# A hybrid decoder layer: prompt values as three rounded products, a third of the convolution's taps on GpSimd, page groups turned together

## The chip, the cores and the metric

The kernel runs on the 8 cores of one Trainium2 chip. Each core runs the same program on its own rows, and the cores don't exchange anything. The metric is the device time of the slowest core in microseconds (us). TensorE multiplies matrices into PSUM banks of 128 x 512 f32 values; VectorE and ScalarE work on SBUF and PSUM; GpSimd works on SBUF; SyncE only issues transfers. Every engine takes its instructions in order, and semaphores tie the engines together.

## The reference, cut to what matters

One layer for a prompt of 2048 tokens and for 8 sequences with 4 new tokens each over 2048 cached ones, all in f32:

```python
h = rms_norm(x, p['norm_pre']); z = h @ p['w_in']
c_q, c_kv, k_r, u_pool, u_conv, gate = jnp.split(z, SPLIT_AT, axis=-1)
...
s = mla_scores(qa_b, qr_b, ckv, krope)                  # prompt: causal
p = jax.nn.softmax(s, axis=-1)
o_lat = jnp.einsum('bhqk,bkr->bqhr', p, ckv)            # "values": probabilities x latents
...
a = u_conv[..., :CONV_W] * jax.nn.sigmoid(u_conv[..., CONV_W:])
y_conv = conv_module(...)      # depthwise conv, 31 taps x 256 channels, LayerNorm, swish, pointwise
mixed = jnp.concatenate([o_att, y_pool, y_conv], axis=-1) * jax.nn.silu(gate)
out = rms_norm(mixed @ p['w_out'], p['norm_post'])
return (x + out, ...)
```

8 heads share one latent row of 128 values per key; a head's attention gives 128 latent values per query, which `w_uv` turns into the head's output.

## The kernel before, in words

Each core owns four strips of 64 prompt tokens (one in each quarter of 512 tokens, so that the causal work is even) and one of the 8 sequences; its own columns are 260 wide (`NO`). `stage1` computes the latents and rotary keys of all 2048 tokens on every core (`lat`, 16 tiles of 128 keys x 128; `latT`, the same turned and split). `stage1b` computes queries, the convolution's and pooling's inputs, the gates and the decode attention. `stage2` is the prompt's attention, with the convolution and the pooling beside it. `stage3` is the output projection, the norm and the stores.

An f32 operand is often split into a rounded half (type fp32r, one pass on TensorE) and the difference; `PASSES` names the three products hi x hi, lo x hi, hi x lo that stand for an f32 product. Weight slabs are split so by `split_slab`: ScalarE rounds (`Copy`), VectorE subtracts.

**stage1b** goes through a list of products, `extras`: `("g", n)` gate product n, `("dl", g)` and `("dk", g)` the transposes of the latents and rotary keys of page group g, `("ds", 0)` the decode scores, which need all four groups, `("s", n)` the first four prompt score units. TensorE takes it in this order, each product in the next of eight banks; ScalarE and VectorE take `taking`, nearly the same order. `taps_under` puts convolution taps (`conv_tap`, one VectorE instruction over 320 elements each, 62 in all) behind given products. GpSimd gathers the cached pages (`gather`) by indirect transfers: group 0 in stage1, groups 1 to 3 ahead of the query norm's root (line 849).

**stage2** works on 8 items (strip, half of the heads), two head pairs each. A pair's scores are one unit of 512 keys for each quarter up to the strip's own (1 to 4 units), in four banks `SB`; VectorE takes maxima, ScalarE exponentials into `prob`. A *fill* turns 2 key tiles x 2 pairs (four transposes, line 1301) into one of two banks `TB`; items have 2, 2, 4, 4, 6, 6, 8 and 8 fills, numbered 0 to 39. `take` copies the bank to `probT`, one of four places: even fills on ScalarE (line 1376), odd ones on VectorE (line 1428). `values` (line 1313) multiplies two tiles of `lat` with it into the bank `OB`.

The order is the list `steps`: `("S", n)` scores of pair n; `("T", i)` the first two fills of item i are turned; `("R", i)` its denominators; `("V", i, half)` its products, where behind the product of fill m fill m + 2 is turned. Every engine walks the same list. In a V step ScalarE does up to two takes, then the exponentials of one pair of the next item, then the other takes; VectorE does each take of its own and some taps behind it (`share`, 2 per fill from strip 1 on), at last the item's output. Fillers stand behind some V steps: the pooling's products, and in items 6 and 7 the convolution's LayerNorm (`MEAN`, `VAR`, `VROWS`) and pointwise products (`PW`, which need a Silu on ScalarE, line 1390). GpSimd computes the pooling sums, then waits for the variance.

**stage3** ends with four scalings of two blocks each on VectorE (line 1642), the residual's addition (two pairs on GpSimd, line 1663, two on VectorE, line 1645) and four stores from SyncE.

Of the kernel before, what the change touches and what calls it, by code (L numbers as in the profile page):

```python
# [26 lines left out]
P = 128  # L27
# [19 lines left out]
EARLY_EXPS, PROB_PAD = 2, 516  # L47
# [10 lines left out]
BANK = 512  # L58
# [7 lines left out]
TAPS = 2 * CONV_K  # L66

# [645 lines left out]
def stage1b(nc, a, k):  # L713
# [3 lines left out]
    with ctx:  # L717
# [47 lines left out]
        extras += [("dl", 2), ("dk", 2), ("g", 1), ("dl", 3), ("dk", 3), ("g", 2), ("ds", 0), ("dn", 0), ("g", 3), ("dm", 0), ("g", 4), ("g", 5)]  # L765
# [41 lines left out]
        with nc.Block() as block:  # L807
# [302 lines left out]
def stage2(nc, a, k):  # L1110
# [3 lines left out]
    with ctx:  # L1114
# [3 lines left out]
        def sem(name):  # L1118
# [6 lines left out]
        sb("pad", [P, PROB_PAD])  # L1125
        prob, probT = sb("prob", [P, 4, SEQ]), sb("probT", [P, 4, BANK])
# [3 lines left out]
        y, yc, ysq, ya = k["y"], sb("yc", [P, 2, NO]), sb("ysq", [P, 2, NO]), sb("ya", [P, 2, NO])  # L1130
        CUTS = spans(NO)
        ve, vr = sb("ve", [P, len(CUTS)]), sb("vr", [P, len(CUTS)])
        PL = SW + 16
        sA, sB, d = sb("sA", [P, 2, SEGS, PL]), sb("sB", [P, 2, SEGS, PL]), sb("d", [P, 2, SEGS, SW])

# [5 lines left out]
                                 "yc", "ysq", "ve", "vr", "yn", "ya", "pool", "d", "outs", "icnt", "mix_ld")}  # L1141
# [34 lines left out]
        SPLIT_AT = (("R", 4), ("R", 5), ("R", 6))  # L1176
        order = []
# [43 lines left out]
        def take(eng, copy, x, parity):  # L1221

            n = fill_no[x]
            if n % 2 != parity:
                return
            filled(eng, x)
            if n >= 4:

                eng.wait_ge(s["pv"], n - 3)
            copy(probT[:, n % 4, :], TB[parity][:, :]).then_inc(tb_free[parity], 1)  # L1230
# [5 lines left out]
        with nc.Block() as block:  # L1236
# [13 lines left out]
            def _(pool):  # L1250
# [24 lines left out]
                for c in range(2):  # L1275

                    step(pool.tensor_tensor(sA[:, c, :, 16:PL], sA[:, c, :, 16:PL], k["icnt"][:, c, :].rearrange("p (s n) -> p s n", s=SEGS), ALU.mult))
                    pool.tensor_tensor(d[:, c, :, :], sA[:, c, :, 16:PL], uT[:, c, :, HALO:SEG], ALU.subtract).then_inc(s["d"], 1)
                pool.wait_ge(s["ve"], 1)
# [3 lines left out]
            def _(pe):  # L1283
# [20 lines left out]
                def values(x):  # L1304
                    i, m = x
                    taken(pe, x)
                    if m == 0 and i:
# [22 lines left out]
                def filler(x):  # L1330
# [7 lines left out]
                    elif kind == "MEAN":  # L1338
                        pe.wait_ge(k["conv"], TAPS)
# [34 lines left out]
            def _(act):  # L1374
                def copy(dst, src):
                    return act.activation(dst, src, ACT.Copy)  # L1376
# [16 lines left out]
                for step in order:  # L1393
                    if step in SPLIT_AT:

                        split_slab(act, ws_sem, k, k["ws3"], None, S_OUT + SPLIT_AT.index(step), False, S_OUT)
                    if step == ("S", EARLY):
                        exps(2)
                        exps(3)
                    elif step[0] == "T":  # L1400
                        for x in fills_of(step[1])[:2]:
                            take(act, copy, x, 0)
                    elif step[0] == "V":
                        i, half = step[1:]
                        xs = turned(i, half)
                        for x in xs[:2]:
                            take(act, copy, x, 0)
                        if 0 < i < len(items) - 1:
                            exps(2 * (i + 1) + half)
                        for c, x in enumerate(xs[2:]):  # L1410
                            take(act, copy, x, 0)
# [14 lines left out]
            def _(dve):  # L1426
                def copy(dst, src):
                    return dve.tensor_copy(dst, src)  # L1428
# [3 lines left out]
                def run_taps(count):  # L1432
                    for m in range(ran[0], min(ran[0] + count, TAPS)):
# [34 lines left out]
                for step in order:  # L1468
# [3 lines left out]
                    if step[0] == "S":  # L1472
                        maxima(step[1])
                    elif step[0] == "T":
                        denominators(step[1])
                        for x in fills_of(step[1])[:2]:
                            take(dve, copy, x, 1)
                    elif step[0] == "V":
                        i, half = step[1:]
                        xs = turned(i, half)  # L1480
                        share = (0, 2, 2, 2)[items[i][0]] * (cut_of(i) if half == 0 else len(fills_of(i)) - cut_of(i))
                        for x in xs:
                            take(dve, copy, x, 1)
# [9 lines left out]
                    elif step[0] == "MEAN":  # L1493
                        run_taps(TAPS)
# [23 lines left out]
def stage3(nc, a, k):  # L1518

    ctx = ExitStack()  # L1520
    with ctx:
# [18 lines left out]
        HP, POOL_PAIRS = HEADS // 2, 2  # L1540
# [6 lines left out]
        with nc.Block() as block:  # L1547
            @block.sync
            def _(sp):
# [5 lines left out]
                def store(g):  # L1555
                    sp.dma_start(a["yT"][2 * g * P:(2 * g + 2) * P, :].rearrange("(m p) n -> p m n", p=P), oT[:, 2 * g:2 * g + 2, :]).then_inc(s["stored"], 16)

                for g, ready, count in ((0, "pool_y", 1), (2, "y", 1), (1, "pool_y", 2), (3, "y", 2)):
                    sp.wait_ge(s[ready], count)
                    store(g)  # L1560
                sp.wait_ge(s["stored"], 16 * (KC // 2))
# [35 lines left out]
            def _(act):  # L1597
# [8 lines left out]
                for m in range(KC):  # L1606
# [5 lines left out]
                    if m + SPLITS < KC:  # L1612
                        split_slab(act, s, k, ws, slab_used, S_OUT + m + SPLITS, False, S_OUT)

            @block.vector
            def _(dve):
# [23 lines left out]
                for g in range(KC // 2):  # L1640
                    pair = oT[:, 2 * g:2 * g + 2, :]
# [202 lines left out]
```

## Time and profile before

| | |
|---|---|
| Time, median of 3 runs | 311.5 us (311.44 to 313.97) |
| Profiled execution, its own time | 311.07 us |
| Its spans, cores 0 to 7 | 309.5, 309.3, 300.7, 306.9, 306.2, 303.8, 304.0, 299.0 us |
| Busy on core 0: TensorE, its weight loads, VectorE, ScalarE, GpSimd | 276.8, 242.7, 197.6, 143.4, 63.7 us |
| Stage 1 and 1b, stage 2, stage 3 on core 0 | to 166, to 268, to 309.5 us |

A busy time is the sum of an engine's instructions in the span, waits not counted. The instructions of an engine overlap a little: a matmul's record lasts until its last row is written, and the next has started by then, so what one costs in a row is the distance of starts and not the duration. The time of the execution is 1.57 us more than the longest span. In 40 equal slices of the span the granted clock of TensorE is full in all but the 19th and the last two.

### The profile page before, as it was taken

To read this page: it belongs to the slowest core of one execution; us is meant where nothing else is said; L and a number is where in the kernel's file an instruction comes from. 1 tells how busy PE (TensorE), PEld (TensorE's weight loads), DVE (VectorE), ACT (ScalarE), POOL (GpSimd) and SP (SyncE) were. 2 spreads that over 40 slices of the span, in tenths; PEclk is the share of its full clock that TensorE was granted. 3 is DMA by queue.
4 is the path that set the end of the run, shared out by engine and by line. 5 is a ranking of instruction groups with operands and counts; after the bars stand their busy time and mean duration, and the time that the engine had idled before them with its cause. 6 is when DMAs were issued, how large, how long until landed. Compare 5 with 4: busy or idle time off the path is not lost. (4 is left out here: it accounts for less than half of the span.)

```text
span 309.5 us, 6047 instructions; the slowest of 8 cores (299.0 to 309.5 us)
## 1 busy us (share of the span) xinstructions
PE 276.8 (89%) x1820; PEld 242.7 (78%) x1826; DVE 197.6 (64%) x421; ACT 143.4 (46%) x325; POOL 63.7 (21%) x91
## 2 busy tenths in 40 slices
PE   7898989799898899969998999999999999799930
PEld 7898989799887878919986777787778888499930
DVE  1455699997532788664636579799897532366341
ACT  3446697784342326332617533554453542644200
POOL 1104186846744000000004700000000010002240
PEclk9999999999999999996999999999999999999975
DMA  6988749466258322553213100000000000192006
GB/s 150 292 252 292 241 152 273 142 210 192 64 153 301 138 69 51 142 131 121 94 45 111 29 2 1 2 0 0 3 0 1 2 0 2 29 309 74 2 0 139
DMA packets 21519, 32.59 MB, mean 105 GB/s; under 512 B 9388, under 2 KB 14640, under 8 KB 21360
## 3 DMA queue, kind: packets, MB, share of 16 engines
q1 hardware_dynamic: 20752, 30.83, 33.3%
q0 software_dynamic: 448, 1.31, 1.5%
q8 instruction: 16, 0.26, 0.4%
q14 instruction: 15, 0.12, 0.1%
q10 hardware_dynamic: 288, 0.06, 0.1%
HBM read 28.94 MB, written 2.47 MB: 101 GB/s over the span
## 5 line engine op out<-in xcount | busy, mean ns | idle before, releaser
L663 PE MATMUL ps<-xo,ws 128*128 128x260 f32 (+2 forms) x336 | 53.2, 317 | 2.3 <-DVE ws L651 2.1
L663 PEld LDWEIGHTS ps<-xo,ws 128*128 128x128 f32 x336 | 49.7, 198 | 3.9 <-issue 3.8
L388 PE MATMUL ps<-xT 128*128 128x256 f32 (+1 forms) x136 | 42.3, 311 | 4.1 <-DVE xT L559 4.1
L1313 PE MATMUL ps<-probT,lat 128*128 128x256 f32 x160 | 41.2, 383 | 1.8 <-DVE probT L1428 1.1
L389 PE MATMUL ps<-wkv,xT 128*128 128x320 f32 (+1 forms) x136 | 41.9, 310 | 0.0
L1313 PEld LDWEIGHTS ps<-probT,lat 128*128 128x128 f32 x160 | 27.8, 190 | 6.7 <-issue 4.3
L683 DVE TENSOR_REDUCE mx<-ps 128x1 f32<-128x512 f32 x40 | 27.1, 689 | 8.9 <-PE ps L675 4.7
L387 PE MATMUL ps<-wkv,xT 128*128 128x160 f32 (+1 forms) x119 | 29.4, 247 | 1.2 <-DVE wkv L601 1.2
L710 DVE SCALAR_TENSOR_TENSOR y<-aT,cols,y 128x320 f32<-128x320 f32 x60 | 30.2, 544 | 0.0
L388 PEld LDWEIGHTS ps<-xT 128*128 128x128 f32 (+1 forms) x136 | 24.9, 183 | 5.4 <-issue 5.2
L1376 ACT ACTIVATE probT<-ps 128x512 f32<-128x512 f32 x20 | 12.0, 598 | 32.9 <-PE ps L1301 32.9
L697 ACT ACTIVATE prob<-ps,nm 128x512 f32<-128x512 f32 x38 | 25.6, 690 | 2.6 <-DVE nm L692 2.6
L651 DVE TENSOR_TENSOR ws<-ring,ws 128x1024 fp32r<-128x1024 f32 x14 | 17.3, 1241 | 13.4 <-ACT ws L656 13.2
L389 PEld LDWEIGHTS ps<-wkv,xT 128*128 128x128 f32 (+1 forms) x136 | 25.2, 185 | 0.0
L1581 PEld LDWEIGHTS ps<-mixed,out_w 128*128 128x128 f32 x192 | 23.1, 188 | 0.4 <-issue 0.4
L1581 PE MATMUL ps<-mixed,out_w 128*128 128x260 f32 x192 | 23.3, 283 | 0.0
L1301 PE MATMUL ps<-ident,prob 128*128 128x128 f32 x160 | 22.8, 273 | 0.2 <-ACT prob L697 0.2
L387 PEld LDWEIGHTS ps<-wkv,xT 128*128 128x128 f32 (+1 forms) x119 | 21.7, 182 | 1.3 <-issue 1.3
L1301 PEld LDWEIGHTS ps<-ident,prob 128*128 128x128 f32 x160 | 19.3, 141 | 3.7 <-issue 1.0
L1428 DVE COPY probT<-ps 128x512 f32<-128x512 f32 x20 | 13.8, 690 | 11.3 <-PE ps L1301 10.9
L672 PE MATMUL ps<-latT,qa 128*128 128x512 f32 x40 | 17.9, 446 | 1.6 <-PEq L807 1.1
L559 DVE TENSOR_TENSOR xT<-tile_place,xT 128x1024 fp32r<-128x1024 f32 (+1 forms) x13 | 16.4, 1259 | 3.5 <-ACT xT L464 3.4
(221 smaller groups left out, 497.0 us busy)
## 6 DMA issues: line engine op xcount, KB each, us to landing
ring<-in_slabs SPq DMA_DIRECT2D x24, 512.0 KB, 4.6
tile_place<-in_xT SPq DMA_DIRECT2D x12, 512.0 KB, 6.4
ring<-in_xT SPq DMA_DIRECT2D x4, 512.0 KB, 9.2
own_place<-in_xo SPq DMA_DIRECT2D x4, 388.0 KB, 8.9
xres<-in_xo SPq DMA_DIRECT2D x1, 1040.0 KB, 5.7
out_yT<-oT SPq DMA_DIRECT2D x4, 260.0 KB, 4.4
out_ckv_p<-lat SPq DMA_DIRECT2D x4, 256.0 KB
own_place<-in_w_uq SPq DMA_DIRECT2D x1, 1024.0 KB
```

What stands on the lines that cost most here:

```text
L387: pe.matmul(z_of(p, 0), xT[:, p % 2, 1, kc, 0:rows], wkv[:, kc, 0, :], start=False, stop=False)
L388: pe.matmul(pairs, xT[:, p % 2, 0, kc, 0:rows], xT[:, p % 2, :, kc, 0:rows], start=(kc == 0), stop=(kc == KC - 1))
L389: last = pe.matmul(both, xT[:, p % 2, 0, kc, 0:rows], wkv[:, kc, :, :].rearrange("p i n -> p (i n)"), start=(kc == 0), stop=(kc == KC - 1))
L651: eng.tensor_tensor(ws[place][:, 1, :, :], raw, f32(ws[place][:, 0, :, :]), ALU.subtract).then_inc(s["slab_lo"], 1)
L663: last = pe.matmul(out, w[:, pw, kc, :], x(px, kc), start=(kc == 0 and m == 0), stop=(kc == KC - 1 and m == 2))
L672: pe.matmul(bank[:, :], q_hi, k["latT"][:, 0, keys], start=True, stop=False)
L683: dve.reduce_max(dst, src, AXX).then_inc(k["mx_done"], 1)
L697: act.activation(dst, bank[:, :], ACT.Exp, bias=k["nm"][:, n, 1:2], accum_out=k["dsum"][:, n, j:j + 1]).then_inc(k["exp"], 1)
L710: dve.scalar_tensor_tensor(y[:, c, :, :], src, tap, y[:, c, :, :], ALU.mult, ALU.add).then_inc(k["conv"], 1)
L1301: last = pe.transpose(TB[fill_no[x] % 2][:, at:at + P], prob[:, (2 * i + e) % 4, kt * P:(kt + 1) * P], ident[:, :])
L1313: last = pe.matmul(OB[:, 0:2 * P], lat[:, kt, :], probT[:, fill_no[x] % 4, at:at + 2 * P], start=(kt == 0), stop=(kt == top))
L1581: last = pe.matmul(OB[m % 2][:, 0:NO], ws[m % SPLITS][:, pw, kc, :], mixed2[:, px, kc, :], start=(q == 0 and t == 0), stop=(q == KC - 1 an ...
```

## The change

Four parts:

1. *Values.* `lat` is split once, four tiles at a time (`rows`, steps `ROWS_AT`), into `lat2`: ScalarE rounds, VectorE subtracts. Each fill is split too: ScalarE writes the rounded half of the turned bank, VectorE the difference, and VectorE alone frees the bank. `values` does three fp32r products for each f32 one. `probT` has three places (`TURNS`) of two halves.
2. *Taps.* VectorE runs 42 taps (`DVE_TAPS`): 22 in stage1b (23 before, at other places) and 20 in stage2. GpSimd does the other 20 as a product and a sum each into `late_y`, and adds it to `y` ahead of `MEAN`.
3. *stage1b.* Page groups 2 and 3 are turned one after the other, ahead of gate product 1. GpSimd gathers groups 2 and 3 behind the root.
4. *stage3.* Scalings, additions and stores go by single blocks: 5 additions on VectorE, 3 on GpSimd, the latter's blocks stored from ScalarE's queue.

Buffers move with it: `lat` ends with stage 1b, and the first output slab's place (`out_w0`) lies over it, so ScalarE waits for the last `rows` ahead of the first `split_slab` of stage 2.

```diff
-        extras += [("dl", 2), ("dk", 2), ("g", 1), ("dl", 3), ("dk", 3), ("g", 2), ...]
+        extras += [("dl", 2), ("dk", 2), ("dl", 3), ("dk", 3), ("g", 1), ("g", 2), ...]
...
-            count = {"u": int(n < 4), "a": 1, "dl": 1, "dq": 1, "g": (0, 0, 1, 1, 2, 1, 1, 0)[n]}.get(kind, 0)
+            count = {"u": int(n < 4), "a": 1 - n % 2, "dl": int(n < 2), "g": (0, 0, 1, 1, 1, 3, 3, 3)[n]}.get(kind, 0)
...
-                gather(pool, a, k, 1, 3)
+                gather(pool, a, k, 1, 1)
                 landed(pool, ("n", 0))
                 pool.tensor_tensor(root_q[:, :], mean_q[:, :], ..., ALU.pow).then_inc(s["rq"], 1)
+                gather(pool, a, k, 2, 2)
...
+        ROWS_AT = (("S", EARLY), ("V", 0, 1), ("V", 1, 1), ("V", 2, 1))
...
+                pool.wait_ge(s["d"], 2)
+                def late_product(m):
+                    ...
+                    pool.tensor_scalar(dst[:, c, :, 0:SW], aT[:, c, :, at:at + SW], <tap>, None, ALU.mult).then_inc(s["late_prod"], 1)
+                def late_sum(m):
+                    ...
+                    pool.tensor_tensor(late_y[:, c, :, :], late_y[:, c, :, :], sB[:, c, :, 0:SW], ALU.add).then_inc(s["late_y"], 1)
+                for m in range(DVE_TAPS, DVE_TAPS + 4):
+                    late_product(m)
+                for m in range(DVE_TAPS + 2, TAPS - 2):
+                    late_sum(m)
+                    late_product(m + 2)
+                for m in (TAPS - 2, TAPS - 1):
+                    late_sum(m)
+                pool.wait_ge(s["late_y"], TAPS - DVE_TAPS - 2)
+                pool.wait_ge(k["conv"], DVE_TAPS)
+                pool.tensor_tensor(y[:, :, :, :], y[:, :, :, :], late_y[:, :, :, :], ALU.add).then_inc(s["conv_sum"], 1)
...
-                        last = pe.matmul(OB[:, 0:2 * P], lat[:, kt, :], probT[:, fill_no[x] % 4, at:at + 2 * P], start=(kt == 0), stop=(kt == top))
+                        for t, (pw, px) in enumerate(((0, 0), (0, 1), (1, 0))):
+                            last = pe.matmul(OB[:, 0:2 * P], lat2[:, pw, kt, :], probT[:, fill_no[x] % TURNS, px, at:at + 2 * P], ...)
...
             def _(act):
+                def take(x):
+                    n = fill_no[x]
+                    filled(act, x)
+                    if n >= TURNS:
+                        act.wait_ge(s["pv"], n - TURNS + 1)
+                    act.activation(probT[:, n % TURNS, 0, :], TB[n % 2][:, :], ACT.Copy).then_inc(s["turned_hi"], 1)
...
                         for x in xs[:2]:
-                            take(act, copy, x, 0)
+                            take(x)
                         if 0 < i < len(items) - 1:
                             exps(2 * (i + 1) + half)
+                        if step in ROWS_AT:
+                            rows(ROWS_AT.index(step))
                         for c, x in enumerate(xs[2:]):
-                            take(act, copy, x, 0)
+                            take(x)
                             if step == ("V", 7, 1):
                                 activated(c)
...
             def _(dve):
+                def take(x):
+                    n = fill_no[x]
+                    dve.wait_ge(s["turned_hi"], n + 1)
+                    dve.tensor_tensor(probT[:, n % TURNS, 1, :], TB[n % 2][:, :], f32(probT[:, n % TURNS, 0, :]), ALU.subtract).then_inc(tb_free[n % 2], 1)
...
                         xs = turned(i, half)
-                        share = (0, 2, 2, 2)[items[i][0]] * (...)
+                        if step in ROWS_AT:
+                            rows(ROWS_AT.index(step))
+                        share = (0, 1, 1, 1)[items[i][0]] * (...)
                         for x in xs:
-                            take(dve, copy, x, 1)
+                            take(x)
                             run_taps(share // len(xs))
...
                     elif step[0] == "MEAN":
-                        pe.wait_ge(k["conv"], TAPS)
+                        pe.wait_ge(s["conv_sum"], 1)
...
-                for g in range(KC // 2):
-                    pair = oT[:, 2 * g:2 * g + 2, :]
-                    ...
+                for m in range(KC):
+                    scale(m)
+                    if m - 1 in DVE_BLOCKS:
+                        dve.wait_ge(s["norm"], m)
+                        dve.tensor_tensor(oT[:, m - 1, :], oT[:, m - 1, :], xres[:, m - 1, :], ALU.add).then_inc(s["y"], 1)
```

## Rows read from the trace of the kernel before

**Rows 1.** Stage table, core 0: us, PE, PEld, DVE, ACT, POOL busy, PEclk, DMA, GB/s

```profile
141.00:142.00 1.00, 1.00 (x7) 1.00 (x6) 0.96 (x3) 0.00 (x0) 0.00 (x0) 0.50 0.24 35
...
200.00:210.00 10.00, 9.93 (x54) 7.94 (x54) 9.65 (x22) 4.76 (x12) 0.00 (x0) 1.00 0.00 0
```

**Rows 2.** Groups by line and form: count, busy us, mean ns, idle before

```profile
L1313 PE MATMUL ps<-probT,lat 128*128 128x256 f32 x160 | 41.2, 383 | 1.8 <-DVE probT L1428 1.1 <-ACT probT L1376 0.2
L1581 PE MATMUL ps<-mixed,out_w 128*128 128x260 f32 x192 | 23.3, 283 | 0.0
...
L590 DVE TENSOR_TENSOR latT<-ps,latT 128x512 fp32r<-128x512 f32 x4 | 2.7, 685 | 3.5 <-ACT latT L490 3.5
L697 ACT ACTIVATE prob<-ps,nm 128x512 f32<-128x512 f32 x38 | 25.6, 690 | 2.6 <-DVE nm L692 2.6
L710 DVE SCALAR_TENSOR_TENSOR y<-aT,cols,y 128x320 f32<-128x320 f32 x60 | 30.2, 544 | 0.0
```

**Rows 3.** Timeline, item 7: start us, us, engine, line, operation

```profile
260.76 1.03 PE L1313 MATMUL ps<-probT,lat 128*128 128x256 f32 x4
...
261.63 0.60 PE L1301 MATMUL ps<-ident,prob 128*128 128x128 f32 x4
262.07 1.03 PE L1313 MATMUL ps<-probT,lat 128*128 128x256 f32 x4
262.38 0.60 ACT L1376 ACTIVATE probT<-ps 128x512 f32<-128x512 f32 x1 [2.01 <-PE ps L1301]
```

**Rows 4.** Timeline, item 5: VectorE's copy and the product that needs it

```profile
230.69 0.68 DVE L1428 COPY probT<-ps 128x512 f32<-128x512 f32 x1
...
231.52 1.10 PE L1313 MATMUL ps<-probT,lat 128*128 128x256 f32 x4 [0.49 <-DVE probT L1428]
```

**Rows 5.** Timeline, stage 1b: a rounding on ScalarE and its difference on VectorE

```profile
115.02 0.42 ACT L959 ACTIVATE qr<-qr 128x256 fp32r<-128x256 f32 x1 [4.66 <-DVE qr L1035]
115.53 0.42 DVE L1037 TENSOR_TENSOR qr<-qr 128x256 fp32r<-128x256 f32 x1 [0.61 <-ACT qr L959]
```

**Rows 6.** Timeline: item 2's first product, item 3's first transposes

```profile
182.12 1.03 PE L1313 MATMUL ps<-probT,lat 128*128 128x256 f32 x4
...
187.15 1.06 PE L1301 MATMUL ps<-ident,prob 128*128 128x128 f32 x8 [0.15 <-ACT prob L697]
```

**Rows 7.** Timeline: the first products of item 5's two halves

```profile
220.36 1.03 PE L1313 MATMUL ps<-probT,lat 128*128 128x256 f32 x4
...
227.40 1.03 PE L1313 MATMUL ps<-probT,lat 128*128 128x256 f32 x4
```

**Rows 8.** Timeline, item 7: its first transposes, Silu's table load, the pointwise products

```profile
253.52 1.07 PE L1301 MATMUL ps<-ident,prob 128*128 128x128 f32 x8
...
263.00 1.28 ACT L1390 ACT_TABLE_LOAD   x1
...
265.54 1.99 PE L1357 MATMUL ps<-ya,pw 128*128 128x260 f32 x8
```

**Rows 9.** Instructions of two lines: ns min/median/max, first and last start

```profile
L613 DVE SCALAR_TENSOR_TENSOR xo<-own_place,cols,xo x8: 618/1030/1383, 32.4 to 59.3; 128x388 fp32r<-128x388 f32 x8
...
L1278 POOL TENSOR_TENSOR d<-sA,uT x2: 858/862/865, 174.3 to 176.1; 128x320 f32<-128x320 f32 x2
```

**Rows 10.** Timeline of TensorE, core 0: decode scores, gate product 3

```profile
135.98 1.02 PE L893 MATMUL ps<-own_place,qas 128*32 128x512 f32 x2 [2.35 <-ACT own_place L974]
...
139.77 5.48 PE L663 MATMUL ps<-xo,ws 128*128 128x260 f32 x24
```

**Rows 11.** Timeline of TensorE, core 1: decode scores

```profile
139.34 1.02 PE L893 MATMUL ps<-own_place,qas 128*32 128x512 f32 x2 [1.46 <-ACT own_place L974]
```

**Rows 12.** Timeline, stage 1b: the query norm's root, the first page transposes

```profile
98.46 0.88 POOL L849 TENSOR_TENSOR root_q<-mean_q,half_k 128x3 f32<-128x3 f32 x1 [2.30 <-DVE mean_q L1019]
...
113.22 0.60 PE L885 MATMUL ps<-ident,tile_place 128*128 128x128 f32 x4
```

**Rows 13.** Timeline, the end: VectorE's first scalings and last addition

```profile
298.66 1.91 DVE L1642 TENSOR_TENSOR oT<-oT,ps 128x520 f32<-128x520 f32 x3 [1.91 <-PE ps L1593]
...
302.08 0.98 DVE L1645 TENSOR_TENSOR oT<-oT,xres 128x520 f32<-128x520 f32 x1
```

More of the change, by code:

```diff
@@ L46 @@
 PAIRS, EARLY = 4 * STRIPS, 4
-EARLY_EXPS, PROB_PAD = 2, 516
+TURNS = 3
+EARLY_EXPS, PROB_PAD = 2, 456
 OWN = STRIPS * SW
@@ L66 @@
 TAPS = 2 * CONV_K
+DVE_TAPS = 42
 COLS = {}
@@ L1219, in bank_read, with rows_of @@
                 eng.wait_ge(s["exp"], unit_no[(n, j)] - len(SB) + 1)
[L1221 to L1230, printed above, removed]
+        def rows_of(part, c):
+            return lat2[:, part, 4 * c:4 * c + 4, :]
         def pv_of_item(i):
@@ L1306, in values @@
                     taken(pe, x)
+                    if i % 2 == 0 and m == 0:
+                        pe.wait_ge(s["rows_lo"], items[i][0] + 1)
                     if m == 0 and i:
@@ L1312, in values @@
                         at = kt % 2 * 2 * P
-                        last = pe.matmul(OB[:, 0:2 * P], lat[:, kt, :], probT[:, fill_no[x] % 4, at:at + 2 * P], start=(kt == 0), stop=(kt == top))
+                        for t, (pw, px) in enumerate(((0, 0), (0, 1), (1, 0))):
+                            last = pe.matmul(OB[:, 0:2 * P], lat2[:, pw, kt, :], probT[:, fill_no[x] % TURNS, px, at:at + 2 * P],
+                                             start=(kt == 0 and t == 0), stop=(kt == top and t == 2))
                     last.then_inc(s["pv"], 1)
@@ L1393, in _ @@
                 for step in order:
+                    if step == SPLIT_AT[0]:
+                        act.wait_ge(s["rows_lo"], len(ROWS_AT))
                     if step in SPLIT_AT:
@@ L1398, in _ @@
                         exps(2)
+                        rows(0)
                         exps(3)
@@ L1426, in _, with rows @@
             def _(dve):
-                def copy(dst, src):
-                    return dve.tensor_copy(dst, src)
+                def take(x):
+                    n = fill_no[x]
+                    dve.wait_ge(s["turned_hi"], n + 1)
+                    dve.tensor_tensor(probT[:, n % TURNS, 1, :], TB[n % 2][:, :], f32(probT[:, n % TURNS, 0, :]), ALU.subtract).then_inc(tb_free[n % 2], 1)
+                def rows(c):
+                    dve.wait_ge(s["rows_hi"], c + 1)
+                    dve.tensor_tensor(rows_of(1, c), lat[:, 4 * c:4 * c + 4, :], f32(rows_of(0, c)), ALU.subtract).then_inc(s["rows_lo"], 1)
                 ran = [k["early_taps"]]
                 def run_taps(count):
-                    for m in range(ran[0], min(ran[0] + count, TAPS)):
+                    for m in range(ran[0], min(ran[0] + count, DVE_TAPS)):
                         conv_tap(dve, k, m)
@@ L1473, in _ @@
                         maxima(step[1])
+                        if step in ROWS_AT:
+                            rows(0)
                     elif step[0] == "T":
@@ L1476, in _ @@
                         for x in fills_of(step[1])[:2]:
-                            take(dve, copy, x, 1)
+                            take(x)
                     elif step[0] == "V":
@@ L1480, in _ @@
                         xs = turned(i, half)
-                        share = (0, 2, 2, 2)[items[i][0]] * (cut_of(i) if half == 0 else len(fills_of(i)) - cut_of(i))
+                        if step in ROWS_AT:
+                            rows(ROWS_AT.index(step))
+                        share = (0, 1, 1, 1)[items[i][0]] * (cut_of(i) if half == 0 else len(fills_of(i)) - cut_of(i))
                         for x in xs:
-                            take(dve, copy, x, 1)
+                            take(x)
                             run_taps(share // len(xs))
@@ L1658, in _ @@
                 pool.wait_ge(s["x_ld"], 16)
-                for g in range(POOL_PAIRS):
-                    pair = oT[:, 2 * g:2 * g + 2, :]
-                    pool.wait_ge(s["norm"], g + 1)
-                    pool.tensor_tensor(pair, pair, xres[:, 2 * g:2 * g + 2, :], ALU.add).then_inc(s["pool_y"], 1)
+                for m in POOL_BLOCKS:
+                    pool.wait_ge(s["norm"], m + 1)
+                    pool.tensor_tensor(oT[:, m, :], oT[:, m, :], xres[:, m, :], ALU.add).then_inc(s["pool_y"], 1)
 def build(nc, a):
```

65 lines of the change are left out of this document (42 added, 23 removed).

## The prediction

> **What bounds the kernel now.** I read the spans of the cores first, then a table of busy time in equal stretches, then the groups by line, then the timeline of the attention stage (166 to 268 us) instruction by instruction. In a stretch of that stage TensorE is busy 9.93 of 10 us, VectorE 9.65 and ScalarE 4.76, at the full clock [rows 1]: TensorE sets the pace, VectorE has hardly any room, GpSimd is idle. So an edit gains there only what it takes from TensorE's issue, and loses whatever it puts into the way from a transpose to the product that needs it.
>
> The unit of work is a fill: four transposes of probabilities into a PSUM bank, one copy to SBUF, two products with latents. A true f32 product is two instructions, 160 for 80 products [rows 2]. In the last item, where nothing else lies between, the four product instructions take 261.63 - 260.76 = 0.87 us of issue, the four transposes 262.07 - 261.63 = 0.44, and ScalarE's copy starts 0.75 after the first transpose [rows 3]. A fill costs 1.31.
>
> **Products.** Three rounded products for each f32 one: the same form in the output projection takes 23.3 us for 192, 0.121 each at 260 columns [rows 2]. Six per fill: 0.73 instead of 0.87, -0.14 for 40 fills, **-5.7 us** if TensorE stays the bound. That is all the attention can gain.
>
> **The way back.** Before, the bank was released by one copy, ScalarE's for even fills, VectorE's for odd ones. Now ScalarE writes the rounded half of every fill and VectorE then subtracts, in series. Hand over: ScalarE to VectorE 115.53 - 115.44 = 0.1 [rows 5]; VectorE's 128x512 difference of a PSUM bank and its rounded half took 0.685 in the latents [rows 2], the copy 0.68; from the start of VectorE's copy to the product 231.52 - 230.69 = 0.83 [rows 4]. First transpose to product: 0.75 + 0.60 + 0.10 + 0.83 = 2.3 us. There are two turning banks, so transpose n+2 follows product n, and two fills cost 0.73 + 2.3 = 3.0 us against 2.6 before: 1.5 a fill instead of 1.31, with TensorE idle for a quarter of it. It happens in the 24 fills that are turned within the V steps; the first two of each item are covered by scores.
>
> The queues of ScalarE and VectorE are in order, so I place the V steps, each half from the start of its first product.
>
> *Items 0 and 1* (to 178.95): VectorE gets two differences of rounded latents and two more takes, 2.5 us, over about 1.9 of gaps, and with the third of the differences it is still late: **+1.2** when item 2 starts its products.
>
> *Item 2, second half.* The fourth group of latents is rounded at V(2,1). On VectorE that step stands ahead of the take of fill 7, but on ScalarE its rounding stands behind two exponentials. ScalarE: take 7 from 3.3 to 3.9, exponentials (0.67 each [rows 2]) to 5.2, rounding to 5.8; VectorE: difference to 6.5, take 7 to 7.2; product at 7.3, end 8.1. Before, from the first product to the next item's transposes it was 187.15 - 182.12 = 5.03 [rows 6]. **+3.0**. It is the largest single wait.
>
> *Item 3*: the loss of the loop and the gain in products cancel, +0.1.
>
> *Item 4*: both takes of a first half now stand ahead of the exponentials on ScalarE, which start at 3.1 instead of 2.1; the next pair's second score needs the bank that they free: 6.1 instead of 5.6. Second half 5.4 instead of 5.15. **+0.8**.
>
> *Item 5*: the same with four exponentials; the first score waits until 3.1 + 0.7 + 0.2 = 4.05, so the half takes 4.05 + 3.95 = 8.0 against 227.40 - 220.36 = 7.04 [rows 7]; in the second half the exponentials end at 5.8 and item 6's transposes wait for them to 6.05, against 5.06. **+1.95**.
>
> *Item 6*: first half 8.0 against 7.44. Second half: ScalarE has takes 28 and 29, four exponentials to 5.8, then takes 30 and 31; fill 30's product starts at 7.35 and the last ends at 8.8, against 7.3. **+2.0**.
>
> *Item 7*: from its transposes to the pointwise products it took 265.54 - 253.52 = 12.0 us [rows 8]. Now 2.3 to the first product, pairs of fills at 3.0, and take 39 stands behind a table load (1.28 [rows 8]) and a Silu (0.6) on ScalarE, where it used to be VectorE's: take 38 from 7.5 to 8.1, take 39 from 9.9, product at 11.3, end at 12.1. 14.4 in all, **+2.4**.
>
> Sum for the stage: +1.2 + 3.0 + 0.1 + 0.8 + 1.95 + 2.0 + 2.4 = **+11.4**, with the cheaper products already in it. Bounds: -5.7 if no handover is exposed, +16 if every wait adds another instruction's length.
>
> **Taps on GpSimd.** 20 of 62 leave VectorE: 22 stay early, 20 run in the stage (39 before), so it saves 19 x 0.50 [rows 2] = 9.6 us there, and gets 20 more takes (13.7) and four differences (2.7): slightly fuller, not emptier. GpSimd does 20 products and 18 sums at 0.86 [rows 9] plus semaphores, some 37 us, from about 178; add 10 for collisions and it ends near 225, then waits for VectorE's last tap (about 240) and adds once. The mean needs it near 247. Hidden; the cover is 5 us. Collisions: VectorE's 128x388 product of two SBUF tensors took 1.03 in the median and 0.62 at least, while GpSimd worked on SBUF beside it [rows 9], +0.41. Four taps stand between a take and the next take on the path (items 4 and 5): **+1.6**, between 0 and 4 x 0.86.
>
> The Trainium skill ("SBUF — State Buffer", Who interferes with whom) says that a VectorE instruction with two SBUF inputs and a GpSimd instruction that reads SBUF exclude each other for a whole instruction, and that one with a single SBUF input is left alone. By that rule a tap or a difference of latents can wait out all of a GpSimd instruction, and the takes can't; the doubled durations of rows 9 agree.
>
> **The front.** Turning the last two page groups before gate product 1 takes ScalarE's copy out from behind a gate and a split. TensorE stood still for it 2.35 us on core 0 [rows 10] and 1.46 on core 1 [rows 11]. On core 0 the granted clock was 0.50 some us later, that is 1.2 GHz [rows 1], and 24 gate products took 5.48 [rows 10] instead of 24 x 0.121 = 2.9 and a drain; without the stall another 2.9 us with the rotary part. So -5.2 on core 0 but only **-1.5** on core 1, which had no such drop and a span of 309.3: the slowest core gets the smaller gain. The taps under gates 5 to 7 cost at most 3 x 0.50 after the last gate, in front of the first row maxima; VectorE has some idle time there: **+0.7** (0 to 1.5). The gathers put behind the root: GpSimd had been waiting 2.30 for the mean, so the root comes no earlier on core 0; the four gather instructions that now follow it, of about 1 us each and with gaps, are over near 105, eight us before the pages are read at 113.22 [rows 12]. Nothing; if the landing took that long, up to +2.
>
> **The end.** VectorE from 298.66 to 303.06, 4.4 us [rows 13]. Now eight scalings at 0.35 and five additions at 0.4, 4.8, perhaps 5.5 with GpSimd's beside them. The first block leaves 1.1 us earlier and the last transfer is half as large; the tail after the last addition was 309.5 - 303.1 = 6.4 for four transfers that queue. I take **-1.5** (-2.5 to +1).
>
> **Sum.** Core 1: -1.5 + 0.7 + 11.4 + 1.6 - 1.5 = +10.7, to 320.0; core 0 to 316.5. The profiled execution took 311.07, 1.6 more than its longest span, so 321.6; its own time is 0.4 under the median of 311.5. I say 321.
>
> **Rivals.**
> 1. *TensorE stays the bound* because ScalarE and VectorE overlap better than my placing: then -5.7, front -1.5, end -1.5: 303 us, faster. For it: TensorE hardly idles now. Against it: the 2.3 us between transpose and product have only 0.44 + 0.73 + 0.44 = 1.6 us of other work to hide behind. It decides where the way back is under 1.6 us; one saved handover doesn't do. 0.08.
> 2. *Half the loss*: scores and fillers cover more, or the wait in item 2 is shorter than 3.0. Without items 2 and 7's stalls: 321 - 5.4 = 315.6; with one thing more, within 1% of now. 0.2.
> 3. *Clock*: TensorE idles 3 us in item 2 and 2 in items 6 and 7. On core 0 a stall of 2.35 was followed by half the clock, worth 2.6 to 2.9 us; twice is +5.5: 326.5. Against it: core 1 kept its clock after 1.46. 0.15.
> 4. *Exclusion on VectorE*: seven of its instructions on the path (four taps, three differences) wait for a whole GpSimd instruction, 7 x 0.86 = 6.0 instead of 1.6: 325.4. 0.12. It is what the page's rule would do at its worst; by rows 9 a median instruction waited half that.
>
> Forecast 0.45. Range 314 to 326.5: it takes in rival 4, most of 2 and the lower part of 3. What a measurement here can tell from no change is about 1%. Faster by over 1% (under 308.4): 0.08, rival 1; within 1%: 0.11, half of rival 2; slower: 0.81.
>
> **What would show it.** L1313's successor at about 0.12 us of issue, three for two; TensorE's idle time in the attention put down to VectorE's take, about 10 us or more; the longest such wait in item 2, before the product of fill 7; a wait of the last fill behind the table load; no wait of the mean for GpSimd; no idle time before the page scores. If TensorE stays over 95% busy from 180 to 268, the forecast is wrong.

## The result, and the profile after

The changed kernel took 323.09 us in the median of four runs (320.64 to 336.15), the one before 311.47 beside it (309.59 to 313.97): ratio 1.034, 95% interval 1.023 to 1.045. It is slower, 2 us above the 321 of the prediction and inside its range. In some runs, one of the four here (336.15), the cores of a die show a lower granted clock and the time is some per cent longer: the ratios, and the times of take39 and order_only below, leave such runs out, and without it the median here is 322.17.

The page of the changed kernel, core 6, its slowest; columns as in [rows 2]:

```profile
span 319.1 us, 6377 instructions; the slowest of 8 cores (315.9 to 319.1 us)
...
L1346 PE MATMUL ps<-probT,lat 128*128 128x256 f32 x240 | 38.1, 297 | 13.7 <-DVE probT L1478 13.7
...
L1415 ACT ACTIVATE probT<-ps 128x512 fp32r<-128x512 f32 x40 | 23.1, 598 | 37.9 <-PE ps L1331 37.9
L1478 DVE TENSOR_TENSOR probT<-ps,probT 128x512 fp32r<-128x512 f32 x40 | 26.8, 687 | 16.3 <-ACT probT L1415 16.3
...
L1290 POOL TENSOR_SCALAR sB<-aT,cols 128x320 f32<-128x320 f32 x18 | 20.8, 1156 | 2.7 <-POOL late_y L1297 2.7
L713 DVE SCALAR_TENSOR_TENSOR y<-aT,cols,y 128x320 f32<-128x320 f32 x40 | 21.4, 564 | 0.0
```

240 products stand where 160 stood, with less busy time (38.1 us for 41.2), but TensorE now idles 13.7 us before them, for VectorE's take; before it was 1.8. Item by item, from the start of its first transposes on TensorE, on core 1 of each profiled execution (three_best: core 2), in us:

| | before | after | rows_late | three_best | one_copy |
|---|---|---|---|---|---|
| first score to item 2 | 18.8 | 20.5 | 20.1 | 20.1 | 19.7 |
| item 2 | 8.2 | 13.0 | 9.3 | 9.3 | 9.1 |
| item 3 | 13.2 | 14.3 | 13.4 | 13.4 | 13.4 |
| item 4 | 14.9 | 15.7 | 16.2 | 16.0 | 15.7 |
| item 5 | 17.2 | 19.2 | 19.1 | 18.0 | 19.2 |
| item 6 | 21.1 | 23.2 | 23.2 | 22.3 | 22.4 |
| item 7, to the pointwise products | 12.0 | 14.8 | 14.8 | 14.4 | 12.0 |
| attention | 105.5 | 120.8 | 116.3 | 113.6 | 111.4 |

Against this stands the front, from the root's transposes to the first prompt score: 65.6 to 72.3 us before by core, 62.8 on all eight now. Core 1 in full: 309.3 - 6.9 (front) + 15.3 (attention) + 1.6 (pointwise to output products) - 0.8 (end) = 318.5. The cores must be compared one by one: core 6, the slowest now, reached the root's transposes at 94.4 us and before at 88.8, in a stretch that the change doesn't touch, while core 1 reached them at 91.0 and 91.1.

**Where item 2 loses.** TensorE, VectorE and ScalarE, core 6: start, us, engine, line.

```profile
185.04 0.95 PE L1346 MATMUL ps<-probT,lat 128*128 128x256 f32 x6 [0.54 <-DVE probT L1478]
189.32 1.19 PE L1346 MATMUL ps<-probT,lat 128*128 128x256 f32 x6 [3.33 <-DVE probT L1478]
190.31 1.91 PE L1331 MATMUL ps<-ident,prob 128*128 128x128 f32 x8
...
187.89 0.69 DVE L1483 TENSOR_TENSOR lat<-lat 128x512 fp32r<-128x512 f32 x1 [2.53 <-ACT lat L1419]
188.50 0.68 DVE L1478 TENSOR_TENSOR probT<-ps,probT 128x512 fp32r<-128x512 f32 x1
...
185.32 0.61 ACT L1415 ACTIVATE probT<-ps 128x512 fp32r<-128x512 f32 x1
...
187.12 0.66 ACT L1419 ACTIVATE lat<-lat 128x512 fp32r<-128x512 f32 x1
```

Take 7 was ready for VectorE at 185.9, when ScalarE had rounded it. VectorE stood instead at the difference of the latents, which waits for a rounding that stands behind two exponentials, and took fill 7 at 188.50. TensorE waited 3.33 us. On core 1 the same wait has this behind it (stage table, columns of [rows 1]):

```profile
186.00:190.00 4.00, 4.00 (x18) 3.88 (x19) 2.81 (x7) 1.19 (x2) 3.75 (x4) 0.59 0.01 2
190.00:194.00 4.00, 4.00 (x26) 3.28 (x24) 2.89 (x6) 0.51 (x3) 3.66 (x5) 1.00 0.01 2
```

The granted clock fell to 0.59 over four us, that is, from 2.4 to 1.2 GHz for most of them, and eight transposes that take 1.04 to 1.07 us in other items took 1.91.

**Item 7**, core 6: the pairs of fills, and the end.

```profile
268.68 0.95 PE L1346 MATMUL ps<-probT,lat 128*128 128x256 f32 x6 [0.20 <-DVE probT L1478]
...
271.76 0.95 PE L1346 MATMUL ps<-probT,lat 128*128 128x256 f32 x6 [0.53 <-DVE probT L1478]
...
273.92 1.28 ACT L1433 ACT_TABLE_LOAD   x1
...
275.72 0.58 ACT L1415 ACTIVATE probT<-ps 128x512 fp32r<-128x512 f32 x1
...
277.24 0.95 PE L1346 MATMUL ps<-probT,lat 128*128 128x256 f32 x6 [1.46 <-DVE probT L1478]
```

Two fills take 271.76 - 268.68 = 3.08 us (2.6 before); the last waits for a take behind the table load and a Silu.

**Behind item 7**, core 1: the pointwise products, 1.99 us before [rows 8], and the stage table at the same place.

```profile
274.62 3.60 PE L1391 MATMUL ps<-ysq,pw 128*128 128x260 f32 x8
```

```profile
274.60:278.60 4.00, 3.62 (x10) 2.37 (x8) 1.13 (x3) 0.00 (x0) 0.00 (x0) 0.57 0.00 0
```

The 1.6 us that core 1 loses between the pointwise and the output products are a second fall of the clock; the other seven cores have full clock there and take 6.05 us, against 6.13 before.

### The profile page after: what moved, and what is told of

Its sections match the earlier page's. It is cut to its first block and busy times, and to the rows that moved or that the text cites. A ratio compares the mean times of both kernels' runs of the same rounds, so it can differ in the third digit from the quotient of the medians.

```text
span 319.1 us, 6377 instructions; the slowest of 8 cores (315.9 to 319.1 us)
## 1 busy us (share of the span) xinstructions
PE 273.4 (86%) x1900; PEld 245.2 (77%) x1906; DVE 204.7 (64%) x432; ACT 156.4 (49%) x349; POOL 103.8 (33%) x131
## 3 DMA queue, kind: packets, MB, share of 16 engines
q0 software_dynamic: 448, 1.31, 1.4%
## 5 line engine op out<-in xcount | busy, mean ns | idle before, releaser
L666 PE MATMUL ps<-xo,ws 128*128 128x260 f32 (+2 forms) x336 | 51.5, 311 | 0.2 <-DVE ws L654 0.2
L1346 PE MATMUL ps<-probT,lat 128*128 128x256 f32 x240 | 38.1, 297 | 13.7 <-DVE probT L1478 13.7
L666 PEld LDWEIGHTS ps<-xo,ws 128*128 128x128 f32 x336 | 48.6, 192 | 1.3 <-issue 1.2
L1346 PEld LDWEIGHTS ps<-probT,lat 128*128 128x128 f32 x240 | 31.3, 190 | 17.2 <-issue 17.1
L1415 ACT ACTIVATE probT<-ps 128x512 fp32r<-128x512 f32 x40 | 23.1, 598 | 37.9 <-PE ps L1331 37.9
L1478 DVE TENSOR_TENSOR probT<-ps,probT 128x512 fp32r<-128x512 f32 x40 | 26.8, 687 | 16.3 <-ACT probT L1415 16.3
L1331 PE MATMUL ps<-ident,prob 128*128 128x128 f32 x160 | 23.6, 280 | 0.6 <-ACT prob L700 0.6
L1290 POOL TENSOR_SCALAR sB<-aT,cols 128x320 f32<-128x320 f32 x18 | 20.8, 1156 | 2.7 <-POOL late_y L1297 2.7
L713 DVE SCALAR_TENSOR_TENSOR y<-aT,cols,y 128x320 f32<-128x320 f32 x40 | 21.4, 564 | 0.0
```

The costliest lines, as they stand in the source:

```text
L666: last = pe.matmul(out, w[:, pw, kc, :], x(px, kc), start=(kc == 0 and m == 0), stop=(kc == KC - 1 and m == 2))
L713: dve.scalar_tensor_tensor(y[:, c, :, :], src, tap, y[:, c, :, :], ALU.mult, ALU.add).then_inc(k["conv"], 1)
L1331: last = pe.transpose(TB[fill_no[x] % 2][:, at:at + P], prob[:, (2 * i + e) % 4, kt * P:(kt + 1) * P], ident[:, :])
L1346: last = pe.matmul(OB[:, 0:2 * P], lat2[:, pw, kt, :], probT[:, fill_no[x] % TURNS, px, at:at + 2 * P], start=(kt == 0 and t == 0), stop=( ...
L1415: act.activation(probT[:, n % TURNS, 0, :], TB[n % 2][:, :], ACT.Copy).then_inc(s["turned_hi"], 1)
L1478: dve.tensor_tensor(probT[:, n % TURNS, 1, :], TB[n % 2][:, :], f32(probT[:, n % TURNS, 0, :]), ALU.subtract).then_inc(tb_free[n % 2], 1)
```

## The experiments

**Theory:** the loss is the way back in series and the queue orders around it; the taps on GpSimd and the end are worth nothing; the front gains by the page order. **Rivals:** collisions with GpSimd, the clock, TensorE's own issue, and, for the front, the moved fetches. "Attention" is from the first prompt score to the pointwise products. The expectations were worked out from rounded times, so a stretch in them can differ from the one here by 0.1 us.

### values_only: only the rounded products, all taps on VectorE

```diff
-DVE_TAPS = 42
+DVE_TAPS = TAPS   # page order, fetches, tap counts and end as before
```

> Kernel before with the first part alone: latents and probabilities split, three products, VectorE frees the bank; all taps on VectorE, stage 1b and the end as before. The stretch from the first prompt score to the pointwise products took 105.3 us before and 120.8 (cores with the full clock) to 124.4 after. Theory (the way back from a transpose to its product runs through ScalarE and VectorE in series): at least as long as after, 121 to 127, as VectorE now also keeps 19 more taps; in all 2% to 5% slower than before. Rival (GpSimd's taps and the port they share with VectorE make the loss): 112 or less, in all under 2.5% slower.

330.6 us, ratio 1.062 (1.055 to 1.069); attention 122.7 to 125.6 by core, 123.6 in the median, where the whole change has 121.9. The products carry the whole loss, and taps that stay on VectorE make it worse. The attention is as expected; the 2% to 5% in all were not, it is 6.2%: 18 us more attention are more than 5% by themselves.

### front_tail and front_only: the other parts without the products

front_tail is the changed kernel with the product and the takes of before and all taps on VectorE, the early ones where the change puts them; front_only leaves out the finer last scaling as well.

> Kernel before with all of the change but values and late taps: page groups 2 and 3 turned together, gathers behind the root, early taps moved (22 instead of 23), single blocks at the end. Theory (the values cost all that the change loses, and its other parts win): root to first prompt score falls from 65.5 to 72 us (by core) to about 63 on all cores, attention stays at 105.3, the tail is 2 to 3 us shorter: 302 to 306 us, 2% to 3% faster than before. Rival (the front's gain is only the skew of the cores between two executions): under 1% faster.

> As front_tail, with the end of the kernel before. Theory: 2.5 us slower than front_tail, since the first scaling to the end took 10.8 us before and 8.0 after. Rival (the tail is bound by the last transfer's landing whatever its size): equal to front_tail within 1 us.

306.13 (ratio 0.982, 0.977 to 0.987) and 306.46 (0.984, 0.977 to 0.992). Attention 105.8 to 106.0, front 62.8 in the median of both (at most 63.9). From the first row transposes of the scaling to the end of the span it is 8.8 to 12.4 us with the finer end and 8.5 to 12.8 without. The front's moves beat the kernel before; the end brings nothing that shows, where 2.5 us were expected. The attention is 0.5 longer than before, all of it between the first score and item 2 (19.3 for 18.8).

### rows_late: VectorE's latent difference behind its takes

```diff
-                        if step in ROWS_AT:
-                            rows(ROWS_AT.index(step))
                         share = (0, 1, 1, 1)[items[i][0]] * (...)
                         ...
                             latents_out(i)
+                        if step in ROWS_AT:
+                            rows(ROWS_AT.index(step))
```

> The changed kernel, with VectorE's differences of latents behind the takes, taps and output of their V step instead of ahead of them. ScalarE's order is unchanged. Theory: the wait of 3.33 us before fill 7's product goes, and with it the fall of the clock that follows it on some cores; 3 to 5 us faster than the changed kernel, so 317 to 320. Rival (ScalarE's exponentials delay fill 7 and item 3's transposes anyway): under 1.5 us faster.

318.24, ratio 1.023 (1.017 to 1.028), attention 116.3 on core 1. Item 2 falls from 13.0 to 9.3, item 3 from 14.3 to 13.4. TensorE, core 1, the same place of item 2:

```profile
180.20 0.95 PE L1346 MATMUL ps<-probT,lat 128*128 128x256 f32 x6 [0.54 <-DVE probT L1478]
182.02 0.95 PE L1346 MATMUL ps<-probT,lat 128*128 128x256 f32 x6 [0.87 <-DVE probT L1478]
182.81 0.93 PE L1331 MATMUL ps<-ident,prob 128*128 128x128 f32 x7
```

The wait is 0.87 for 3.33, and the transposes behind it run at full clock. So of the 15.3 us on core 1, 4.5 were the place of the three latent differences in V steps, 3.7 of them in item 2, where the longest wait is the fourth difference's, and 0.9 in item 3, which starts at the slowed clock.

### one_copy: rows_late, the product needs ScalarE's take alone

VectorE's take, the low half of the probabilities, is left out and ScalarE's frees the bank; the product that needed the low half takes the rounded one again, so three are issued as in the change.

> rows_late without VectorE's difference of the turned probabilities: ScalarE's rounded copy alone frees the bank, and the third of the three products uses the rounded half again (their low half is left out of the result). TensorE's and ScalarE's work is unchanged. Theory (VectorE's stage in series is the loss): first transpose to product 0.75 + 0.60 + 0.15 = 1.5 us, under the 1.6 of other work, so the loop is TensorE's again; left are ScalarE's queue waits (first scores of items 5 and 6, fill 30, fill 39). Attention 105 to 109 us, against 116.2 to 118.6 in rows_late. Rival (three products with their weight loads are themselves slower than 0.12 each in this mix): over 113.

313.57, ratio 1.000 (0.997 to 1.004); attention 111.4 on five cores, above the 105 to 109 expected and under the 113 of the rival. The second stage costs 116.3 - 111.4 = 4.9 us: 2.8 of it in item 7, which is back at 12.0, and 0.8 in item 6. That is the series and VectorE's time for its takes together (26.8 us busy), which this run doesn't part. But items 5 and 6 keep 2.0 and 1.3 of their loss; here the series is innocent. Item 5's first half, TensorE, core 1:

```profile
216.99 0.60 PE L1331 MATMUL ps<-ident,prob 128*128 128x128 f32 x4
219.15 0.47 PE L675 MATMUL ps<-latT,qa 128*128 128x512 f32 x1 [1.56 <-ACT prob L700]
```

The scores wait for exponentials, which stand behind both takes on ScalarE.

### exps_first: rows_late, exponentials behind one take in first halves

```diff
-                        for x in xs[:2]:
+                        ahead = 1 if half == 0 and 0 < i < len(items) - 1 else 2
+                        for x in xs[:ahead]:
                             take(x)
...
-                        for c, x in enumerate(xs[2:]):
+                        for c, x in enumerate(xs[ahead:]):
```

> rows_late with ScalarE's order in the first halves take, exponentials, take, as the even fills had it before, instead of take, take, exponentials. Theory: the first score of the next pair no longer waits for its bank (1.56 us in item 5, 0.68 in item 6, 0.63 in item 4): 2 to 3 us faster than rows_late, the take behind has the scores to hide under. Rival (VectorE stands behind that take until the exponentials are done, its maxima come late and with them the next exponentials): no gain, or up to 2 us slower.

317.22, ratio 1.017 (1.010 to 1.024); attention 113.9 to 115.2, median 114.0, against 116.7 in rows_late. The order on ScalarE is worth 2.4 us on cores with full clock, 2.7 in the median.

### take39: rows_late, the two last takes ahead of the Silus

> rows_late with ScalarE's last take ahead of the Silu's table load instead of behind it. Theory: the last product comes 1.5 to 1.9 us earlier, but the pointwise products then wait for the Silus, which start 0.6 later than they did: 1.0 to 1.5 us faster than rows_late in the stretch from first score to pointwise products. Rival (the Silus take the place of the take): under 0.5 us.

317.05 us, ratio 1.017 (1.009 to 1.025); attention 115.9 on its best cores for 116.3. The table load left the way of take 39, and the Silus now stand in the way of the pointwise products: of the 1.0 to 1.5 us expected 0.4 remain, as the rival had it. From the pointwise to the output products it is 6.1 us on every core, where rows_late has 6.9 to 7.7 on five (granted clock 0.58 over four us there on core 7). But three cores now take 15.6 to 15.9 us for item 7 instead of 14.4, with 0.57 over four us on cores 2 and 3: the fall of the clock comes at another place.

### three_best: all three orders at once

> The changed kernel with all three queue edits at once: the row differences behind the takes, the softmax of the next item behind the first take in first halves, and the two last takes ahead of the pointwise Silu. If each edit removed a wait of its own, the attention comes to 113.7 us (114.1 with the first two, 116.2 to 115.9 for the third) and the time to about 316.5; if the Silus are late for the pointwise mix in turn, to 317.5. In both cases it stays 1.5 to 2% over the kernel before: the series of two engines itself is not removed by any order.

315.67, ratio 1.007 (1.003 to 1.012); attention 113.5 to 113.6 on four cores and 115.1 on the others, whose granted clock was 0.95 from 240 to 275. The order edits add up (116.3 - 2.4 - 0.4 = 113.5), as expected, and the time is 0.8 under the 316.5. The 1.5 to 2% over the kernel before were too high mostly because that kernel was slower beside this one: 313.6 us in the median, where it had 311.1 beside rows_late. The series stays: TensorE still waits 11.0 us for VectorE's take.

### late_taps, and late_taps_again: f32 products, 20 taps on GpSimd

front_tail with the last 20 taps on GpSimd and one VectorE tap per fill.

> front_tail with the change's 20 late taps on GpSimd, f32 products and one copy a fill as before. Theory (TensorE bounds the attention when the handover is one copy): attention stays within 1 us of front_tail's 105.9, VectorE's instructions with two SBUF inputs get longer while GpSimd works (taps from 0.54 to some 0.65 in the mean), GpSimd's longer than 0.86; in all within 0.5% of front_tail. Rival (the shared port makes VectorE late for its copies and maxima): attention 108 or more.

> The kernel that kept the front's two moves, the narrow last scaling and the 20 last taps on GpSimd, with the values in one float32 product, a second time, beside the runs of this call. Its attention took 105.4 to 105.5 us and its undisturbed runs 304.2 to 307.3. Theory: taps on GpSimd are free but hidden anyway, so it comes to 305 to 306.5, 1.6 to 2% under before, like the same kernel with all taps on VectorE (306.1); under 304.5 would say that they bring something of their own.

Ratios 0.976 (0.968 to 0.984) and 0.971 (0.968 to 0.973), at 304.2 to 307.3 us and 304.4 to 307.8 us. Attention 105.4 to 105.5 for 105.9. So the taps cost nothing and give 0.4 us of attention. These are the lowest ratios here, but front_tail took 305.6 to 306.3 us and never ran beside them, so whether the kernel as a whole is faster by it is not settled.

### order_only and gather_only: what carries the front

```diff
-        ... ("dk", 2), ("g", 1), ("dl", 3), ("dk", 3), ("g", 2), ...
+        ... ("dk", 2), ("dl", 3), ("dk", 3), ("g", 1), ("g", 2), ...   # order_only
-                gather(pool, a, k, 1, 3)      # ahead of the root
+                gather(pool, a, k, 1, 1)
...
+                gather(pool, a, k, 2, 2)      # gather_only: behind it
```

> The kernel before with one edit: page groups 2 and 3 are turned together ahead of the gated steps. Together with the moved fetches this gained 2.8 to 9.6 us per core from the first root transposes to the first prompt score (62.8 us where before has 65.5 to 72.3). Theory A (the order carries it): the stretch falls to about 64 us on every core, and the time to about 306.5. Theory B (the moved fetches carry it: in the changed kernel it is VectorE's mean of the queries that stops waiting 4 us): the order removes only the 1.5 to 2.4 us stall on the page copies with the clock fall behind it, so the stretch stays at 64 to 70 and the time comes to 308.5 to 310.

> The kernel before with one edit: the fetches of page groups 2 and 3 are issued behind the root instead of ahead of it. Theory B: VectorE's mean of the queries runs right behind its predecessor and the root queries come 2 to 4 us earlier; the stretch from root transposes to first prompt score falls by 2 to 4 us on each core, the time to 308 to 309.5. Theory A: the fetches only move a wait; nothing (311), or 1 us slower, because the page copies that the gated steps stand behind come later.

gather_only: 309.8 us, ratio 0.989 (0.980 to 0.998); front 65.5 to 69.1, median 65.6, where before has 68.2. order_only: 312.88 and 313.04, two runs, too few for a ratio, where either theory had 310 or less; front 67.1 to 73.0, median 68.6, no gain. VectorE's mean of the queries, core 0 of before and of gather_only:

```profile
98.14 0.16 DVE L1019 TENSOR_SCALAR mean_q<-ps 128x3 f32<-128x3 f32 x1 [4.05 <-remote]
```

```profile
93.26 0.16 DVE L1020 TENSOR_SCALAR mean_q<-ps 128x3 f32<-128x3 f32 x1
```

The idle time of 2.2 to 4.1 us ahead of the mean is there on cores 0 to 3 of before, 2.2 to 5.0 on those of order_only and 1.6 to 3.3 on those of values_only, the three kernels with all fetches ahead of the root. With the fetches behind it, one core of 88 waits for the mean (core 5 of exps_first, 1.59), and there TensorE's sums are late. The order alone removes the page wait and meets another one, with the clock behind it (core 4, timeline and stage table):

```profile
128.11 1.06 PE L893 MATMUL ps<-own_place,qas 128*32 128x512 f32 x8
...
137.29 0.29 PE L910 MATMUL ps<-ident,mx_d 128*128 128x128 f32 x1 [3.21 <-DVE mx_n L1076]
```

```profile
138.00:142.00 4.00, 4.00 (x23) 4.00 (x22) 2.41 (x6) 3.14 (x6) 0.00 (x0) 0.58 0.49 167
```

VectorE is late with the row maxima: all eight cores wait 3.2 us here, and on seven the granted clock falls behind it. In front_only, where the transposes of the last page groups have no taps behind them, the same wait is 0.95 to 1.0 us on six cores, and no core slows there. That the taps make this difference is not shown, since front_only moves the fetches too. Order and moved taps on top of the fetches bring 65.6 to 62.8; moved taps alone weren't run.

## Why the prediction was right, and where not

The sign held, and so did the mechanism of the attention, item by item. That the number held too is luck: two errors cancel. On core 1 the attention lost 15.3 us for 13.0 with the collisions, and 1.6 behind it for nothing; the front gained 6.9 for 0.8, and the end 0.8 for 1.5. In all +9.2 for +10.7.

- **Products**: -0.14 a fill held. Six products and four transposes take 1.15 to 1.16 us of issue, 1.31 before.
- **Way back**: on core 6, first transposes of item 7 at 263.17, first product at 265.60, 2.4 for 2.3; pairs of fills at 3.08 for 3.0. Held.
- **Items 4, 5, 6**: +0.8, +2.0, +2.1 for +0.8, +1.95, +2.0. The prediction put them down to ScalarE's order. For 5, and half of 6, the runs bear it out: one_copy keeps the loss, three_best takes 1.2 and 0.9 of it away. In item 4 the same edit left +1.1, so what its 0.8 is stays open.
- **Item 7**: +2.8 for +2.4. Without the second stage all of it is gone (one_copy), although the table load is still there; with the table load behind the takes 0.4 is gone (take39). The size was nearly right, the share of the table load was too high: a Silu takes the place of the take.
- **Item 2**: +4.8 for +3.0. The cause held. The second half gave +3.3 on core 6 (190.31 - 181.96 = 8.35 for 5.03), +0.3 over the term; on core 1, where the clock had slowed, +3.7. The first half gave +1.1, and rows_late, which moves the third latent difference behind the takes too, takes 0.6 of that away.
- **Item 3**: +1.1 for +0.1. In rows_late it is +0.2; the rest is the clock after item 2's stall. This is rival 3, given 0.15, and it came true in part: on core 1 about 1.4 us in items 2 and 3 and 1.6 behind item 7. On cores 0, 3, 5 and 7 attention took 123.1 to 124.5 us, where the others have 120.8, and on core 0 the clock also stood at 0.89 from 240 to 260 and 0.94 from 260 to 280.
- **Items 0 and 1**: the term that was most under its size. It was to be +1.2 when item 2 starts its products; it was +1.7 to item 2's transposes and 1.1 more to its first product, +2.8.
- **Collisions**, +1.6 for four taps and rival 4: the taps were only a little longer. Minimum, median and maximum in ns, core 6:

```profile
L713 DVE SCALAR_TENSOR_TENSOR y<-aT,cols,y x40: 529/544/851, 114.8 to 238.7; 128x320 f32<-128x320 f32 x40
```

  The mean of 564 is 20 ns over the 544 before. On cores 0, 3, 5 and 7 single taps lost more, up to 1151 - 544 = 607 ns on core 3, and in rows_late the mean is 612. Of the four latent differences the third took 0.98 to 1.00 us beside the taps, for 0.69 in values_only; the second took 1.26 to 1.28 in both, beside the pooling's sums on GpSimd. The takes didn't grow: 687 ns, and 688 in values_only, where GpSimd has no taps. Rival 4 is refuted in size, as values_only's attention is no shorter and late_taps' no longer. The Trainium skill ("SBUF — State Buffer", Who interferes with whom) spares an instruction with one SBUF input, and the takes agree; for taps its lock for a whole GpSimd instruction, 0.86 to 1.16 us here, would be an upper end, and the longest tap lost 851 - 544 = 307 ns on this core. In late_taps_again, on core 6, one lost 0.64 us.
- **GpSimd's taps hidden**: held with more cover than said; on core 6 GpSimd was done near 216.5 us and waited 22.9 for VectorE's last tap, for the 15 of the prediction, and TensorE didn't wait for the mean.
- **Front**: the step that failed. The fetches were costed at nothing, with the argument that GpSimd waited for the mean anyway [rows 12]. It did, but the mean itself was 4 us late on VectorE, and I did not read what it waited for. gather_only shows that the idle time goes with the fetches' place: 2 to 4 us on cores 0 to 3, the slower ones before (core 0 and 1: 309.5 and 309.3). Page order with moved taps was priced at -1.5 + 0.7 on core 1 and gave another 2.8. Part of the front is the clock: over it the mean granted clock was 0.95 to 0.98 on six cores of before, and full on all eight of the changed kernel. The taps under the last gates, priced at +0.7, may be the 0.5 that front_only has between the first score and item 2, which neither order_only nor gather_only has. Core 1: -6.9 for -0.8.
- **End**: -1.5 predicted. Between front_only and front_tail nothing shows; on core 1 -0.8, and it varies by 3 us between cores.
- **Behind the attention**: +1.6 from the pointwise to the output products on core 1, which the sum put at nothing. It is rival 3 again.

## What to carry to other kernels

Once a product needs two engines in series, much of the time isn't in the new instruction's length but in what stands ahead of it on both queues. There is no one order: the latent differences had to go behind the takes, and the exponentials ahead of the second one. Ask at each step which wait ends last, and price the two halves of each stage alike. Reordering brought back 7.2 of 15.3 us here; 4.9 belong to the second stage, which no order tried removed, and at least 3 stay open. When a row says that an engine waits for another, follow the other one a step further before a move is costed at nothing.

## What the runs showed of the hardware

- A stall of 3.33 us on TensorE was followed by the granted clock at 0.59 over four us; of 0.87 us, in the same place, by no fall. In between the stall's length alone doesn't tell: at the decode scores of before, 2.35 us went with a fall on cores 0 and 6 and not on core 2, and 1.80 and 1.73 with one on cores 4 and 5, where 1.72 on core 7 did not.
- Six fetches in a row on GpSimd, ahead of a pow, go with 1.6 to 5.0 us of idle time on VectorE, ahead of an instruction that reads PSUM and whose sums ended at 94.0 on core 0 (92.63 and 1.40 long) while it began at 98.14. Only cores 0 to 3 show it, in all three kernels with that order. How the fetches hold it up stays open; that it goes with them is shown.
- A product of 128x320 by a column took GpSimd 1.16 us in the mean and 1.08 at least, a sum of the same size 0.89: the multiplication by a column was the dearer one.
